# Attention values stationary, probabilities moving, two heads in the two column halves of TensorE

**Profiler page.** One profiled execution on the slowest core, in us unless ns is written; L12 is line 12 of the kernel. 1 busy time (PEld: TensorE's weight loads), 2 busy tenths in 40 slices (PEclk: granted clock), 3 DMA queues, 4 the chain that ended last, 5 costly groups with the idle time before them and its releaser, 6 DMA issues.

```text
span 2228.9 us, 28450 instructions
## 1 busy us (share of the span) xinstructions
PE 2135.6 (96%) x10509; PEld 1726.7 (77%) x10509; DVE 1464.0 (66%) x1650; ACT 1216.0 (55%) x1282; POOL 37.6 (2%) x89
## 2 busy tenths in 40 slices
PE   6999998899999999999998999999999999999997
PEld 3977667688888887877666888888888888888886
DVE  2465454534333333556456888888888888888887
ACT  3354453423332222453554777777777777777774
POOL 1000000000000000000000000000000000000000
PEclk7999899999999999999998999999999999999999
DMA  7315452222222210213643999999999999999994
GB/s 266 102 57 189 152 191 96 92 95 94 94 94 96 100 58 12 80 58 123 215 159 112 369 340 361 363 329 367 334 361 336 369 338 361 361 330 363 345 366 149
DMA packets 246753, 483.61 MB, mean 217 GB/s; under 512 B 7926, under 2 KB 21036, under 8 KB 246684
## 3 DMA queue, kind: packets, MB, share of 16 engines
q1 hardware_dynamic: 245088, 478.84, 60.5%
q10 hardware_dynamic: 972, 2.33, 0.3%
q0 software_dynamic: 624, 1.56, 0.2%
HBM read 481.64 MB, written 1.05 MB: 217 GB/s over the span
## 4 chain that ended last, share of the span: by engine, by line
PE 85%; DVE 6%; ACT 5%; issue 3%; DMA 1%; SPq 0%; ACTq 0%; DVEq 0%
PE bank L863 24%; PE bank L865 24%; PE bank L864 24%; PE bank L1098 2%; PE bank L887 2%; PE bank L1081 1%; ACT W1H L621 1%; DVE W1L L626 1%; PE bank L1255 1%; PE bank L898 1%; PE bank L1061 1%; PE bank L1057 1%; PE bank L1219 1%; PE bank L1060 1%; DMA ring<-in_mod_w 1%
## 5 line engine op out<-in xcount | busy, mean ns | idle before, releaser
L626 DVE TENSOR_TENSOR W0L<-ring,W0H 128x2048 fp32r<-128x2048 f32 x126 | 288.8, 2292 | 114.4 <-ACT W0H L621 114.4
L626 DVE TENSOR_TENSOR W2L<-ring,W2H 128x2048 fp32r<-128x2048 f32 x126 | 288.6, 2291 | 109.9 <-ACT W2H L621 109.9
L626 DVE TENSOR_TENSOR W1L<-ring,W1H 128x2048 fp32r<-128x2048 f32 x126 | 288.5, 2289 | 91.0 <-ACT W1H L621 90.9
L621 ACT ACTIVATE W2H<-ring 128x2048 fp32r<-128x2048 f32 x126 | 241.7, 1918 | 154.5 <-PE bank L865 147.1
L621 ACT ACTIVATE W1H<-ring 128x2048 fp32r<-128x2048 f32 x126 | 241.8, 1919 | 125.5 <-PE bank L865 125.5
L621 ACT ACTIVATE W0H<-ring 128x2048 fp32r<-128x2048 f32 x126 | 241.8, 1919 | 50.0 <-PE bank L865 49.9
L863 PE MATMUL bank<-W1H,TH 128*128 128x512 f32 x560 | 220.3, 393 | 9.2 <-DVE TL L2210 7.4
L863 PE MATMUL bank<-W2H,TH 128*128 128x512 f32 x560 | 218.5, 390 | 0.0
L865 PE MATMUL bank<-W1H,TL 128*128 128x512 f32 x560 | 218.1, 390 | 0.0
L864 PE MATMUL bank<-W1L,TH 128*128 128x512 f32 x560 | 218.1, 390 | 0.0
L865 PE MATMUL bank<-W2H,TL 128*128 128x512 f32 x560 | 218.0, 389 | 0.0
(11 more groups left out here) (336 smaller groups left out, 3898.9 us busy)
## 6 DMA issues: line engine op xcount, KB each, us to landing
ring<-in_moe_wg SPq DMA_DIRECT2D x112, 1024.0 KB, 6.2
ring<-in_moe_wu SPq DMA_DIRECT2D x112, 1024.0 KB, 6.4
ring<-in_moe_wd SPq DMA_DIRECT2D x112, 1024.0 KB, 6.3
ring<-in_mod_w SPq DMA_DIRECT2D x48, 1024.0 KB, 7.3
ring<-in_ffn_wg SPq DMA_DIRECT2D x14, 1024.0 KB, 5.0
ring<-in_ffn_wu SPq DMA_DIRECT2D x14, 1024.0 KB, 5.0
ring<-in_ffn_wd SPq DMA_DIRECT2D x14, 1024.0 KB, 5.0
ring<-in_w_in SPq DMA_DIRECT2D x16, 768.0 KB, 4.3
```

Source lines behind the costliest of these rows:

```text
L621: act.activation(hi, raw, ACT.Copy).then_inc(split_hi, 1)
L626: dve.tensor_tensor(lo, raw, hi.bitcast(F32), ALU.subtract).then_inc(split_lo, 1)
```

**Old kernel.**

| what | value |
|---|---|
| time, median of 3 runs (lowest to highest) | 2231.45 us (2226.95 to 2233.48) |
| time of the profiled execution | 2230.71 us |
| its span | 2228.9 us |
| TensorE matmul busy | 2135.6 us, 96% |
| TensorE weight load busy | 1726.7 us, 77% |
| VectorE busy | 1464.0 us, 66% |
| ScalarE busy | 1216.0 us, 55% |
| chain that ended last | PE 85%, DVE 6%, ACT 5%, issue 3%, DMA 1% |
| mean rate of DMA over the span | 217 GB/s |

**Computes.**

```python
s = einsum('bhgqd,bhkd->bhgqk', q, k) * scale      # each attention head
o = einsum('bhgqk,bhkd->bhgqd', softmax(s), v)
mix = concat([mlstm_out(h, og, m_norm), oa, ol])   # 384 + 384 + 256 = 1024 columns
x = x + g_a * (mix @ w_out)                        # output projection
```

**Change tried.** For attention, the value product takes the values (64 columns) as the stationary operand and the transposed probabilities (128 columns) as the moving one. Its output is the head's output transposed, 64 partitions by 128 tokens; an even head goes to partitions 0 to 63 and an odd head to 64 to 127, two heads (two units where a unit is one head) in one bank, alternating by block of keys. Since a row's sum now lies along the moving dimension, the probabilities are scaled before their transpose (`normalise`, VectorE), in place of the output after it. The mLSTM units keep their form. The attention output stands transposed in ATT and needs only its split; 3 blocks of 128 columns, not 8, are transposed in `out_project`, and the projection goes through the blocks in the order MIX_ORDER, attention first, before the mLSTM columns are normalised. The first piece of w_out is split at the end of `heads`, into a new place; `keep_warm` in `out_project` is dropped, and the mLSTM units stand in other places between the attention units.

```diff
@@ -130,19 +130,35 @@
     groups = []
     for t in query_tiles(layer):
         if t < 2:
-            groups += [[("A", hs, t) for hs in pair] for pair in (((0, 1), (3, 4)), ((2, 6), (5, 7)), ((8, 9),))]
+            groups += [[("A", hs, t) for hs in pair] for pair in (((0, 1), (3, 4)), ((2, 7), (5, 6)), ((8, 9),))]
         else:
-            groups += [[("A", (h,), t), ("A", (h + 3,), t)] for h in range(3)] + [[("A", (h,), t)] for h in range(AH, AH + LH)]
+            groups += [[("A", (h,), t) for h in pair] for pair in ((0, 3), (1, 4), (2, 5), (6, 7), (8, 9))]
     mem = [("M", (h,), t) for h in range(MH) for t in memory_tiles(layer)]
-    out, share, due = [], len(mem) / sum(len(g) for g in groups), 1
+    out, done, per = [], 0, 1.1 * len(mem) / sum(len(g) for g in groups)
     for g in groups:
-        if mem and due >= 1:
+        while mem and MH * len(memory_tiles(layer)) - len(mem) <= per * done:
             out.append(mem.pop(0))
-            due -= 1
         out += g
-        due += share * len(g)
+        done += len(g)
     assert not mem
     return out
+
+
+def value_groups(layer):
+
+    out = []
+    for i, u in enumerate(mixer_units(layer)):
+        v = mixer_units(layer)[i - 1] if i else u
+        if u[0] == v[0] == "A" and len(u[1]) == len(v[1]) == 1 and u[2] == v[2] and u[1] in ((3,), (4,), (5,), (7,), (9,)):
+            out[-1].append(i)
+        else:
+            out.append([i])
+    return out
+
+
+def value_group(layer, i):
+
@@ -160,6 +176,7 @@
 
 
 TURN_AFTER, VALUES_AFTER, OUT_AFTER = 2, 3, 4
+MIX_ORDER = (4, 5, 6, 7, 3, 0, 1, 2)
@@ -229,17 +246,17 @@
                         plan.add(("C", L, decay_rows_for(L, units[i]), d), 7)
             if 0 <= i - TURN_AFTER < len(units):
                 plan.add(("T", L, units[i - TURN_AFTER]), 3 + i % 2)
-            if 0 <= i - VALUES_AFTER:
-                plan.add(("O", L, units[i - VALUES_AFTER]), 5 + i % 2)
+            if 0 <= i - VALUES_AFTER and value_group(L, i - VALUES_AFTER)[-1] == i - VALUES_AFTER:
+                plan.add(("O", L, units[i - VALUES_AFTER]), 5 + value_groups(L).index(value_group(L, i - VALUES_AFTER)) % 2)
 ...
         gs = (0, 1) if L == 0 else (1,)
+        for k in range(3):
+            plan.add(("outT", L, k), 6 + k % 2)
         for g in gs:
             for half in range(2):
                 plan.add(("gateA", L, g, half), 4 + half)
-        for k in range(KT):
-            plan.add(("outT", L, k), k % 4)
         for half in range(2):
             for t in query_tiles(L):
                 plan.add(("out", L, half, t), 4 * half + t)
 ...
         XN = view(bigA, 0, NT, D)
-        OROW = XN
+        MROW = view(bigA, 0, NT, MW)
+        ATT = view(bigA, NT * MW, 5, TOK)
 ...
+        WCH, WCL = over("WCH", "mix", 7360, [P, SLOT]), over("WCL", "mix", 7360 + SLOT, [P, SLOT])
         pairs = {"A": (WAH, over("WAL", "mix", 11456, [P, SLOT])),
+                 "C": (WCH, WCL),
                  "B": (over("WBH", "bigA", 0, [P, SLOT]), over("WBL", "bigA", SLOT, [P, SLOT]))}
 ...
-                for half in range(2):
-                    load(kn(a["w_out"][L], 4 * half, 4, 512 * c, 512), 4, 512, ("out", L, c, NT - 1) if half else None, "AB"[half])
+                for half in (1, 0):
+                    load(kn(a["w_out"][L], 4 * half, 4, 512 * c, 512), 4, 512, None if half else ("out", L, c, NT - 1), "CA"[half])
@@ -973,11 +992,20 @@
                 if not half:
                     mm.then_inc(tile_used, 1)
 
-            def rows_product(names, ts, columns):
-
-                banks = [product(name) for name in names]
-                for half in range(2):
-                    rows_half(banks, ts, columns, half)
+            def out_half(banks, ts, ks, ready=None):
+
+                w = split_tile()
+                for n in range(0, 4, 2):
+                    for t, (o, full) in zip(ts, banks):
+                        for k in ks[n:n + 2]:
+                            if ready and t == ts[0]:
+                                pe.wait_ge(ready, MIX_ORDER.index(k) + 1)
+                            mm = three(o[:, :], features(MIX_ORDER.index(k), slice(t * P, (t + 1) * P)),
+                                       (w[0][:, k % 4, :], w[1][:, k % 4, :]), k == MIX_ORDER[0], k == MIX_ORDER[-1])
+                        if ks[n + 1] == MIX_ORDER[-1]:
+                            mm.then_inc(full, 1)
+                if ks[-1] != MIX_ORDER[-1]:
+                    mm.then_inc(tile_used, 1)
@@ -1072,30 +1100,27 @@
                                 mm.then_inc(full, 1)
 
                 def turn(i):
-                    if units[i][0] == "A":
-                        evacuated(pe, ("S", L, units[i]))
-                    else:
-                        pe.wait_ge(sem(f"weights_ready{L}"), rank[i] + 1)
+                    pe.wait_ge(sem(f"{'probabilities' if units[i][0] == 'A' else 'weights'}_ready{L}"), rank[i] + 1)
                     o, full = product(("T", L, units[i]))
                     for b in range(len(units[i][1]) * keys(units[i]) // P):
                         mm = pe.transpose(o[:, b * P:(b + 1) * P], PA[:, i % 2, b * P:(b + 1) * P], ident)
                     mm.then_inc(full, 1)
 
-                def values(i):
-                    kind, hs, t = units[i]
-                    evacuated(pe, ("T", L, units[i]))
-                    o, full = product(("O", L, units[i]))
-                    nb = keys(units[i]) // P
-                    for x, h in enumerate(hs):
-                        for b in range(nb):
-                            if kind == "M":
-                                v, n = PMV[:, b, h * MD:(h + 1) * MD], MD
-                            elif h < AH:
-                                v, n = PAVCQ[:, b, 64 * (h // 3):64 * (h // 3) + 64], 64
-                            else:
-                                v, n = VM[:, b, h - AH, :], 64
-                            at = (x * nb + b) * P
-                            mm = pe.matmul(o[:, x * n:(x + 1) * n], PT[i % 2][:, at:at + P], v, start=b == 0, stop=b == nb - 1)
+                def values(group):
+                    for i in group:
+                        evacuated(pe, ("T", L, units[i]))
+                    o, full = product(values_of(L, group[0]))
+                    kind, hs, t = units[group[0]]
+                    nb = keys(units[group[0]]) // P
+                    for b in range(nb):
+                        for i in group:
+                            for x, h in enumerate(units[i][1]):
+                                turned = PT[i % 2][:, (x * nb + b) * P:(x * nb + b + 1) * P]
+                                if kind == "M":
+                                    mm = pe.matmul(o[:, 0:MD], turned, PMV[:, b, h * MD:(h + 1) * MD], start=b == 0, stop=b == nb - 1)
+                                    continue
+                                v = PAVCQ[:, b, 64 * (h // 3):64 * (h // 3) + 64] if h < AH else VM[:, b, h - AH, :]
+                                mm = pe.matmul(o[64 * (h % 2):64 * (h % 2) + 64, 0:P], v, turned, start=b == 0, stop=b == nb - 1)
                     mm.then_inc(full, 1)
 ...
-                    if 0 <= i - VALUES_AFTER:
-                        values(i - VALUES_AFTER)
+                    if 0 <= i - VALUES_AFTER and value_group(L, i - VALUES_AFTER)[-1] == i - VALUES_AFTER:
+                        values(value_group(L, i - VALUES_AFTER))
@@ -1130,17 +1155,20 @@
                         mm.then_inc(full, 1)
 
             def out_project(L):
+                ts = query_tiles(L)
+                banks = [product(("out", L, 0, t)) for t in ts]
+                out_half(banks, ts, MIX_ORDER[0:4], sem(f"mix_features{L}"))
+                pe.wait_ge(sem(f"mix_ready{L}"), 1)
+                for k in range(3):
+                    o, full = product(("outT", L, k))
+                    for t in ts:
+                        mm = pe.transpose(o[:, t * P:(t + 1) * P], MROW[:, t, k * P:(k + 1) * P], ident)
+                    mm.then_inc(full, 1)
                 spread(L, "gateA", 2)
-                keep_warm(("outT", L, 0), (2, 1)[L])
-                pe.wait_ge(sem(f"mix_ready{L}"), 1)
-                for k in range(KT):
-                    o, full = product(("outT", L, k))
-                    for t in query_tiles(L):
-                        mm = pe.transpose(o[:, t * P:(t + 1) * P], OROW[:, t, k * P:(k + 1) * P], ident)
-                    mm.then_inc(full, 1)
-                columns_ready(L, "outT")
-                for c in range(2):
-                    rows_product([("out", L, c, t) for t in query_tiles(L)], query_tiles(L), [slice(0, 512)] * NT)
+                out_half(banks, ts, MIX_ORDER[4:8], sem(f"mix_features{L}"))
+                banks = [product(("out", L, 1, t)) for t in ts]
+                for n in (0, 4):
+                    out_half(banks, ts, MIX_ORDER[n:n + 4])
@@ -1570,6 +1598,10 @@
                         .then_inc(sem(f"decay_ready{L}"), 1)
 
                 def turned(i):
```

(130 more changed lines are left out.)

6 lines of the change are left out of this document (3 added, 3 removed).

**Estimate beforehand.** TensorE was taken to set the pace in the heads, 58.78 us busy of 60.00. From 2231 us, minus 21.5 (values), plus 9 (waits), minus 7 (output projection) gave 2211.5, stated as 2212, range 2200 to 2227.

**After the run.** Change in run time: -0.59%.

The changed kernel takes 2219.91 us (median of 5 runs, 2213.78 to 2221.64), the kernel before 2232.7 us in the same series (5 runs); the ratio is 0.9941, 95% interval 0.9924 to 0.9958. It is faster by about 13 us.

What follows compares the result with a forecast made beforehand.

Steps and rivals of the forecast that it cites:

- Value product: Attention value products in both layers' heads: paired blocks in two column halves, 22 us in place of 43.5, 21.5 us off.
- The price of 0.22 us a block: Value product: four key blocks take 0.87 us, so 0.22 a block; a pair in two halves costs about the same.
- Waits given back: Heads: transposes wait for VectorE's scaling of the probabilities, putting 9 us of new waits on TensorE.
- The reason given for the waits: Heads: scaling, 0.48 us, stands behind an mLSTM unit's weighing in VectorE's in-order program; the transpose follows only two shorter units later.
- Output projection: After the heads: attention half starts earlier, five of eight blocks lose their transposes; net 3.5 us off per layer, 7 in all.
- the split's delay: End of the heads: splitting w_out inside the last units delays the tail by about 2 us.
- The other side: Heads: 50 attention units lose 0.8 us each waiting for VectorE, 40 us, kernel at 2242; slower given 0.08.

**Why the prediction was right in direction and too large.**

The prediction was 2212 us in a range of 2200 to 2227: 21.5 us off for the value product, 9 us given back in new waits on TensorE, 7 us off for the output projection. The kernel took 2219.91 us, 12.8 less than before and not the 19.5 of the sum. The direction and the range held, but the sum is made up otherwise. Below, a product "holds" TensorE from its first matmul to the start of the next other one, waits left out.

**Main cause of the measured outcome.** The output projection gives the gain: from the last value product to the end of the projection it took 62.2 and 35.0 us in the two layers and now takes 54.6 and 29.8, 12.8 us less. The heads' stages give none: 236.5 us before, 238.5 after. Their value product holds TensorE 19.0 us less, and this is a true gain: with the operands' roles alone put back the heads took 19.5 us longer, some 14 at an equal clock (an estimate that takes out half the difference in time at the lower of TensorE's two clock levels), and the kernel 2238.53 us, 1.0061 of the kernel before and not 0.9941. It is taken back by waits of TensorE for VectorE's scaling (8.0 us), 3.6 us more for the mLSTM weights, 4.8 us behind the early split of w_out, and by transposes that hold TensorE 5.3 us longer: four of them last 0.59 us up to the start of a value product in the new form and 0.44 up to that of an mLSTM product, where both were 0.44 before. With the roles put back they held it 3.1 us less.

**Value product, predicted 21.5 us.** The mechanism was right: two heads in the two halves take 1.02 us where one took 0.91. The price of 0.22 us a block was read from a row of 0.87 us that is an mLSTM unit's product, of 96 columns; attention's own cost 0.23 us. A pair of blocks now costs 0.26 us (10.3 us for 40 pairs in layer 1), not the 0.22 assumed, and measured it is 19.0 us off. The Trainium skill, page "TensorEngine Tiling (Array Packing)", section "When to Use Tiling", advises just this swap of the operands with two column tiles where the moving side is at most 64 wide; its section "Theoretical Speedup" gives up to 2 times. By it the trace agrees: 1.82 us for two heads to 1.02, a factor of 1.8.

**Waits given back, predicted 9 us: the step that failed.** By the prediction's terms the heads were to get 8.5 us shorter (21.5 off, 9 of waits and 4 of the early split given back), and they got 2.0 longer. The new waits for VectorE came to 11.6 us (8.0 for the scaling, 3.6 for the mLSTM weights), 2.6 more than forecast, and those behind the split to 4.8, 0.8 more. The largest piece that is missing had no term at all: the transposes, which hold TensorE 5.3 us longer. With the 2.5 us that the value product missed these come to 11.2, for a gap of 10.5.

The reason given for the waits, that the scaling stands behind the weighing of mLSTM units and that 50 units lose a little each, held in part only. In the trace the transposes of 14 of the 50 units waited for the scaling. With the scaling alone put into the kernel before, transposes waited 2.4 us for it and the time did not change (ratio 1.0004, 0.9984 to 1.0023). With the scaling moved ahead of the weighing, its waits did fall, from 8.0 to 3.4 us, but those for the mLSTM weights rose from 8.2 to 14.3, and the kernel took 2222.99 us. And with the pairing undone, so that each unit has its own value product again, the waits for both fell in layer 1 from 7.5 to 2.9 us with the scaling kept. That is not because TensorE has more to do: with the operands' roles put back and the pairing kept its value product was as long, and the waits stayed at 7.4. So in layer 1 it is the pairing, with two units' products behind every second unit and none behind the first, that uncovers VectorE's chain. The prediction never priced the pairing. Undoing it is no gain by itself, since only the pairing fills both halves: the value product held TensorE 20.7 us longer then, and the kernel took 2229.7 us.

**How much of it was avoidable.** With the scaling left out, a third buffer for the turned probabilities and the split put behind the last copies, all in one kernel, the heads took 222.6 us and the kernel 2204.3: the heads were 13.9 us shorter than before, some 9 at an equal clock. One at a time the three brought 4.6, 5.8 and 5.4 us in the heads. Each of these is blurred by the clock, as the time at the lower clock in the heads went from 22.8 us to 35.0, 17.0 and 17.0; at an equal clock they are some 11, 3 and 2.5 us. So the scaling is the largest of the three.

**Output projection, predicted 7 us.** It was too small because it charged the split's delay here; without that, 11 us stand against the measured 12.8. In the kernel before the first product started 18.6 and 10.6 us after the last value product, and now starts after 2.0 and 2.3. Of that 9.0 and 3.1 us come back inside the projection, where the mLSTM transposes, the gate's spreading and low clock now lie. In the whole stretch TensorE was busy 85.9 us before and now is 78.3, with 18 transposes in place of 48, and it stands still for 6.2 us in place of 11.2. With the split put behind the last copies the projection took 2.3 us longer and the heads 5.4 less. How the rest divides between the order of the blocks and the fewer transposes no run shows, since neither was put back. The first 13 and 11 products start 0.43 us apart, not 0.23; TensorE had stood for 2.4 and 2.0 to 2.3 us ahead of them. With warming matmuls put into these waits the granted clock stayed at 1.00 and the projection took 3.1 us less in the two layers. The warming matmuls that the change dropped stood elsewhere, and the clock was about the same with them (0.95 and 0.85 in the two layers, now 0.93 and 0.89). The Trainium skill, page "TensorE: Matmul & The Clock Gate", section "Wait — 56ns, not 53.3ns?", states 426.7 ns from start to start for 512 columns at the lower level and 215.7 at the upper; the trace agrees with the first (0.43 us), and for these products it has 227 ns at the second, which is what counts here.

**The other side.** The strongest case for slower, 0.8 us lost by each of 50 units in waits for VectorE, 40 us, did not come; measured were 11.6 us.

**What stays open.** The waits for the mLSTM weights (8.2 us, 4.6 before) go with the pairing: undone, they were 4.0. Open is what makes the waits for the scaling in layer 0, of which 4.0 of 5.1 us stayed with the pairing undone; the scaling alone in the kernel before made 1.4 there. The order of the units changed as well, in layer 0 and in the last 11 of the 28 units of layer 1, and it was not tried alone. In the first 17 units of layer 1, where it is the same, transposes waited 1.4 us before, 4.4 after and 1.7 with the pairing undone, so there the order is not the cause. Nor is it shown how much of layer 0's heads is clock: the kernel before had 23.9 us at the lower level there and the changed one 16.0, which alone favours the changed kernel by some 4 us (estimate: half the difference), so at an equal clock its heads would look worse than they do.

**What to carry to other kernels.**

Before an engine's work is shortened inside a software pipeline, read what else the rewrite needs: an operation in the middle of the chain, products bunched in pairs, a buffer held longer. The scaling alone cost 2.4 us of waits, with paired products 8.0, and all of it together what a true gain of 19 us on the busiest engine brought (14 to 19, as the clock blurs it). When the gain doesn't show, put back the fast part alone: if the time rises by its full worth, it was never the part that failed, and the search belongs to what came with it. And start a long product with whatever half of its input is ready first: the stretch in which that was done, with fewer transposes, holds the whole gain here.

**What the runs showed of the hardware.**

One column half alone gains nothing. With the pairing undone, one head of four blocks in one half held TensorE for 1.01 us (timeline of that kernel, layer 1):

```profile
1081.94 1.09 PE L1120 MATMUL bank<-mix 128*64 128x128 f32 x8
1082.95 1.92 PE L903 MATMUL bank<-ring,cwide 128*32 128x512 f32 x16
```

Two heads in both halves take 1.02 us, and one head in the old form 0.91 on average. So the new roles are slower by themselves and pay only when both halves are filled.

The way into the new form costs too. Four transposes lasted 0.44 us up to the first matmul of a value product in the old form and 0.59 up to that of one with 64 columns stationary (medians at the upper clock level).

The granted clock fell at different places in kernels that differ by one small edit: in layer 1's heads the time at the lower level was 6.8 us in the changed kernel and 19.1 with the scaling left out, though TensorE waited less there. Half of such a difference, some 6 us by estimate, is as large as the effects looked for, so stages are to be compared by what held TensorE and by its waits, and not by length alone.
